# Hybrid decoder layer on eight cores: 1/rms applied after the projections, and a new table of landing slots for the weights

### What is the reference?

```python
u = rms_norm(x, norm1_g)                       # x * rsqrt(mean(x*x) + EPS) * g
z = u @ w_in                                   # 1024 -> 2560: q, k, v, xl, gl
q, k = partial_rope(q), partial_rope(k)
attn = dilated_attention(q, k, v)              # 8 heads of 64
xc = conv_b + sum(pad(xl)[:, j:j+S] * conv_w[j] for j in range(4))
r, i = sigmoid(xc @ w_r + b_r), sigmoid(xc @ w_i + b_i)
log_a = -8 * r * softplus(-lam)
h_lru = scan(a=exp(log_a), b=sqrt(-expm1(2*log_a)) * i * xc)
lru = gelu(gl) * h_lru
h = x + concat(rms_norm(attn, attn_out_g), rms_norm(lru, lru_out_g)) @ w_out
f = square(relu(rms_norm(h, norm2_g) @ w_mlp_up))      # 1024 -> 4096
out = rms_norm(h + f @ w_mlp_down, final_g)            # 4096 -> 1024
```

### What does the change do?

- The raw rows of x are turned as soon as they land. VectorE multiplies the turned tile by the gain (now per partition) into `u_full`, from which the high and low halves are taken. 1/rms is applied later: as ScalarE's scale when k, q/gl and v are evacuated, and for xl by VectorE with `row_scale`, which two new matmuls (`spread_scales`) lay across the partitions. The loads of the broadcast gain (0.5 MB) and of the pad mask (0.25 MB) are gone; the scan is restarted at a sequence's start by zeros that GpSimd writes into `decay_a`.
- Low halves overwrite the raw weights; high halves go to slots of their own. 18 slots of 1.05 MB: 11 free ones, 3 in the memory of `xs` and `u_full`, 4 in that of `u`.
- `conv_in`, `hidden`, `gate_r`, `gate_i`, `decay_a` hold two blocks instead of four; recurrence(c) and gate_output(c) come between the blocks, and block c+2 waits for output c. The fourth tap of the convolution goes from VectorE to ScalarE, the evacuation of xl from ScalarE to VectorE.
- xl's units are cut by columns, so blocks 0 and 1 need one unit only. The splits of k come in three and two pieces, that of v after xl block 1. There are 8 warming matmuls instead of 14.

```diff
+FREE_SLOTS, START_SLOTS, U_SLOTS = 11, 3, 4
+X0, U0 = FREE_SLOTS, FREE_SLOTS + START_SLOTS
+FRONT_SLOTS = (0, 2, 4, 5, 6, 7, 8, 10, X0 + 1, X0 + 2, 0, 1, 2, 3)
+MLP_SLOTS = (4, 5, 6, 7, 10, X0, U0, U0 + 1, U0 + 2, U0 + 3, X0 + 1, 8, X0 + 2, 9, 0, 1, 2, 3)
+HI_SLOTS = {UNIT_K: 1, UNIT_K + 1: 3, UNIT_XL: 9, UNIT_XL + 1: X0, UNIT_V: 8, UNIT_V + 1: 9}
...
                 if k >= ring:
                     sp.wait_ge(mlp_used, k - ring + 1)
...
+                elif k < 3:
+                    sp.wait_ge(qg_used, k + 1)
+                elif k == 3:
+                    sp.wait_ge(step_done, STEP_Q + 1)
+                elif k < 7:
+                    sp.wait_ge(step_done, STEP_V)
+                elif k < 10:
+                    sp.wait_ge(step_done, STEP_V + slot - U0)
+                elif k < 14:
                     sp.wait_ge(step_done, STEPS)
                 else:
-                    sp.wait_ge(step_done, STEP_V)
+                    sp.wait_ge(out_used, slot + 1)
...
             load_x(ROW_ORDER[0])
-            sp.dma_start(gain[:, :], norm1_g.to_broadcast([P, D_MODEL])).then_inc(gain_in, 16)
             load(UNIT_K)
...
-            load(UNIT_QG)
-            load(UNIT_QG + 1)
-            sp.wait_ge(lo_done, 2)
-            load(UNIT_QG + 2)
-            sp.wait_ge(lo_done, 4)
-            load(UNIT_QG + 3)
-            sp.wait_ge(row_normed, TILES)
-            load(UNIT_XL)
-            load(UNIT_XL + 1)
+            for q in range(4):
+                load(UNIT_QG + q)
             for q in range(2):
-                sp.wait_ge(qg_used, q + 1)
-                load(UNIT_V + q)
-            sp.wait_ge(qg_used, 3)
-            load(UNIT_OUT)
-            sp.wait_ge(step_done, STEP_Q + 1)
-            load(UNIT_OUT + 1)
-            for q in range(2):
-                sp.wait_ge(lo_done, 2 * (5 + q))
-                load(UNIT_OUT + 2 + q)
-            for k in range(6):
+                load(UNIT_XL + q)
+            sp.wait_ge(rows_turned, TILES + 1)
+            sp.wait_ge(sq_done, TILES)
+            load(UNIT_V)
+            sp.wait_ge(u_ready, TILES + 1)
+            load(UNIT_V + 1)
+            sp.wait_ge(step_done, STEP_Q)
+            for q in range(4):
+                load(UNIT_OUT + q)
+            for k in range(9):
                 load_mlp(k)
...
@@ gpsimd @@
-            pool.dma_start(mask[:, :], pad_mask).then_inc(mask_in, 16)
...
-            for c in range(CB):
-                pool.tensor_scalar(hidden[:, c, :], mask[:, :], params[...], None, ALU.mult).then_inc(mask_bias, 1)
...
+                pool.tensor_tensor(starts, starts, bias8[:, KEYS:].rearrange("p (t e) -> p t e", e=2), ALU.mult).then_inc(restarted, 1)
...
@@ tensor @@
             def turn_rows(n):
-                pe.wait_ge(row_normed, n + 1)
+                pe.wait_ge(x_in[t], 16)
...
+            def spread_scales():
+                pe.wait_ge(rstd_ready, TILES)
+                pe.wait_ge(gained, TILES)
+                pe.matmul(bank(OWN_SPREAD, 1), sel[OWN:P, :], rstd[OWN:P, TILES - 1:TILES], start=True, stop=True).then_inc(own_spread, 1)
+                pe.wait_ge(diag_ready, TILES)
+                pe.matmul(bank(SCALE_SPREAD), ones[:, :], scale_diag[...], start=True, stop=True).then_inc(scale_spread, 1)
...
-            keep_warm(2, 14)
+            keep_warm(2, 8)
             for kt in range(KEY_TILES):
                 keys(kt)
+            spread_scales()
             own_input()
             lru_input(0)
...
             turn_keys(0)
             turn_keys(1)
+            turn_keys(2)
+            turn_own()
             lru_input(1)
             gates(0)
-            turn_keys(2)
-            turn_own()
             lru_input(2)
...
@@ scalar @@
+            def last_tap(c):
+                act.wait_ge(xl_evac, c + 1)
+                if c >= 2:
+                    act.wait_ge(y_done, c - 1)
+                act.activation(hidden[:, c % 2, :], conv_in[:, c % 2, CONV_WIDTH - 1:], ACT.Identity, bias=..., scale=...).then_inc(tap_done, 1)
...
             gate_tanh(0)
             decays(0)
+            act.wait_ge(gl_arg_ready, 1)
+            act.activation(gl_sq[:, :], gl_arg[:, :], ACT.Tanh, scale=(2.0 / np.pi) ** 0.5).then_inc(gl_tanh, 1)
+            split_hi(UNIT_V + 1)
+            root(0)
+            last_tap(2)
...
@@ vector @@
+            def gain_blocks(n, kbs, count):
+                dve.wait_ge(rows_turned, count)
+                dve.tensor_tensor(u_full[:, n % 2, kbs, :], turned[:, kbs, :], gain[:, kbs, :], ALU.mult).then_inc(gained, 1)
...
+            def evacuate_lru(c):
+                dve.wait_ge(step_done, STEP_XL + c + 1)
...
+                dve.tensor_tensor(dst, bank((STEP_XL + c) % 4)..., row_scale..., ALU.mult).then_inc(xl_evac, 1)
...
+            split_lo(UNIT_V + 1)
+            recurrence(0)
+            gate_output(0)
+            evacuate_lru(2)
+            conv(2)
...
-            for c in range(CB):
-                recurrence(c)
-                gate_output(c)
```

More of the change, by code:

```diff
@@ L60, in raw_uses, with pieces_before, pieces_to, layer_kernel @@
     return sum(raw_slot(m) == raw_slot(n) for m in range(n))
-def layer_kernel(nc, x_rows, x_own, w_stream, params_in, gate_w_in, norm1_g, final_g,
-                 eye_sel, bias_table, rope_table, pad_mask, out):
+def pieces_before(n):
+    return sum(len(SPLIT_PIECES[m]) for m in SPLIT_PIECES if m < n)
+def pieces_to(n, quarter):
+    return pieces_before(n) + next(k + 1 for k in range(4) if sum(SPLIT_PIECES[n][:k + 1]) > quarter)
+def layer_kernel(nc, x_rows, x_own, w_stream, params_in, gate_w_in, final_g,
+                 eye_sel, bias_table, rope_table, out):
     f32, f32r = mybir.dt.float32, mybir.dt.float32r
@@ L84, in place @@
             return given
-        raw = [sb(f"raw{s}", [P, UNIT]) for s in range(RAW_OWN)]
         consts = sb("consts", [P, 2 * P])
@@ L117, in layer_kernel @@
[L117 to L138, removed]
+        qg_rows, u_own, prob_t, u2, h_part = place("own", 3 * WIDTH, [("qg_rows", [P, WIDTH]), ("u_own", [P, KB, OWN])],
+                                                   [("prob_t", [P, PAIRS, KEY_TILES, P])], [("u2", [P, KB, OWN]), ("h_part", [P, COLS])])
@@ new lines, in layer_kernel @@
+        q_bd = sb("q_bd", [P, PAIRS, P])
+        gate_w = sb("gate_w", [P, 2, CB, P])
+        row_squares, scale_diag, values = place("values", KEY_TILES * WIDTH, [("row_squares", [P, D_MODEL]), ("scale_diag", [P, TILES, P])],
+                                                [("values", [P, KEY_TILES, WIDTH])])
+        gl_sq = sb("gl_sq", [P, CB * OWN])
+        gl_arg = sb("gl_arg", [P, CB * OWN])
+        conv_in, hidden, gate_r, gate_i, decay_a, f, z_rows, h, y, y_out, squares = place(
+            "recurrence", 2 * (5 * SEQ + CONV_WIDTH - 1),
+            [("conv_in", [P, 2, SEQ + CONV_WIDTH - 1]), ("hidden", [P, 2, SEQ]), ("gate_r", [P, 2, SEQ]), ("gate_i", [P, 2, SEQ]),
+             ("decay_a", [P, 2, SEQ])],
+            [("f", [P, PANEL_PAIRS, CB, 2, OWN]), ("z_rows", [P, 2, COLS]), ("h", [P, COLS]), ("y", [P, COLS]), ("y_out", [P, COLS]),
+             ("squares", [P, COLS])])
@@ new lines, in layer_kernel @@
+        raw, split = [], []
+        for s in range(FREE_SLOTS):
+            as_raw, as_split = place(f"free{s}", UNIT, [(f"raw{s}", [P, UNIT])], [(f"split{s}", [P, UNIT], f32r)])
+            raw.append(as_raw)
+            split.append(as_split)
+        xs, u_full, *tenants = place("start", START_SLOTS * UNIT, [("xs", [P, TILES, D_MODEL]), ("u_full", [P, 2, KB, P])],
+                                     [(f"raw{X0 + k}", [P, UNIT]) for k in range(START_SLOTS)],
+                                     [(f"split{X0 + k}", [P, UNIT], f32r) for k in range(START_SLOTS)])
@@ L140, in layer_kernel @@
+        raw += tenants[:START_SLOTS]
+        split += tenants[START_SLOTS:]
+        u, *tenants = place("columns", U_SLOTS * UNIT, [("u", [P, TILES, 2, KB, P], f32r)],
+                            [(f"raw{U0 + t}", [P, UNIT]) for t in range(U_SLOTS)])
+        raw += tenants
         banks = [ctx.enter_context(nc.psum_tensor(f"ps{n}", [P, 2 * COLS], f32)) for n in range(4)]
@@ L185, in wait_raw, with hi_lo, pieces @@
             eng.wait_ge(raw_in[raw_slot(n)], 16 * (raw_uses(n) + 1))
+        def hi_lo(n):
+            return split[HI_SLOTS[n]], split[raw_slot(n)]
+        def pieces(n):
+            at = 0
+            for k, quarters in enumerate(SPLIT_PIECES[n]):
+                yield k, slice(at * COLS, (at + quarters) * COLS)
+                at += quarters
         block = ctx.enter_context(nc.Block())
@@ L253, in _ @@
                   .then_inc(final_gain_in, 16)
-            for k in range(6, UNITS - UNIT_MLP):
+            for k in range(9, UNITS - UNIT_MLP):
                 load_mlp(k)
@@ L321, in _ @@
             rope_tile(qg_rows[0:OWN, :], KEY_TILES, OWN)
+            pool.wait_ge(bias_in, 16)
+            for c in range(CB):
+                pool.wait_ge(a_sq_done, c + 1)
```

(158 more changed lines are left out.)

221 lines of the change are left out of this document (112 added, 109 removed).

### What does the profiler show before the change?

The page is one execution under the profiler, slowest core; times in us unless marked ns, Lnnn a source line. Parts: engine busy times, 40 slices in busy tenths (PEclk is TensorE's granted clock), DMA queues, the critical chain, the costliest instruction groups (busy, mean ns, idle before and its releaser), DMA issues.

```text
span 192.2 us, 1941 instructions; the slowest of 8 cores (187.8 to 192.2 us)
## 1 busy us (share of the span) xinstructions
PE 165.1 (86%) x766; PEld 96.1 (50%) x766; DVE 67.7 (35%) x112; ACT 57.7 (30%) x89; POOL 31.5 (16%) x48
## 2 busy tenths in 40 slices
PE   7479999998987999999998979999999685767660
PEld 7479888535865867768884423333332121121210
DVE  0038743837694958773693130000000000000021
ACT  2249632246613375819723010120020011010011
POOL 1101470999950000000001101000000000000001
PEclk9957999999999999999999999999999999999998
DMA  5999999999995000899967999999999999999912
GB/s 147 221 341 344 344 346 317 301 312 290 329 324 242 2 0 0 240 281 286 331 228 223 334 331 346 336 344 346 334 346 344 356 344 358 324 331 341 320 78 55
DMA packets 8568, 52.97 MB, mean 276 GB/s; under 512 B 1136, under 2 KB 1264, under 8 KB 2800
## 3 DMA queue, kind: packets, MB, share of 16 engines
q1 hardware_dynamic: 7872, 51.51, 81.3%
q0 software_dynamic: 320, 1.05, 1.7%
q10 hardware_dynamic: 368, 0.29, 0.5%
HBM read 52.58 MB, written 0.26 MB: 275 GB/s over the span
## 4 chain that ended last, share of the span: by engine, by line
issue 38%; PE 37%; DMA 9%; DVE 8%; ACT 5%; POOLq 0%; POOL 0%; SPq 0%; ACTq 0%; DVEq 0%
PE ps L343 7%; PE ps L338 6%; PE ps L336 6%; PE ps L337 6%; DMA raw<-w_stream_dram 5%; DMA gain<-norm_g_dram 4%; PE ps L541 3%; DVE hidden L872 3%; PE ps L355 2%; PE ps L419 2%; PE ps L420 2%; DVE hidden L850 2%; DVE gate_i L871 1%; PE ps L446 1%; PE ps L472 1%
## 5 line engine op out<-in xcount | busy, mean ns | idle before, releaser
L343 PE MATMUL ps<-raw,f 128*64 128x512 f32 x64 | 29.9, 599 | 6.7 <-DMA raw<-w_stream_dram 6.7
L343 PE MATMUL ps<-raw,u 128*64 128x512 f32 x64 | 29.3, 598 | 4.8 <-DMA raw<-w_stream_dram 4.3
L344 PE MATMUL ps<-raw,f 128*64 128x512 f32 x64 | 29.9, 600 | 0.0
L344 PE MATMUL ps<-raw,u 128*64 128x512 f32 x64 | 29.3, 599 | 0.0
L276 POOL TENSOR_TENSOR rstd<-mean_sq,minus_half 128x1 f32<-128x1 f32 x8 | 5.3, 667 | 130.8 <-DVE mean_sq L908 130.5
L991 DVE TENSOR_TENSOR y<-ps,h 128x512 f32<-128x512 f32 x1 | 0.7, 692 | 68.3 <-PE ps L344 68.3
L343 PEld LDWEIGHTS ps<-raw,f 128*64 128x64 f32 x64 | 7.9, 136 | 27.3 <-issue 15.7
L336 PE MATMUL ps<-w_hi,u 128*128 128x512 f32 x48 | 19.9, 415 | 0.0
L343 PEld LDWEIGHTS ps<-raw,u 128*64 128x64 f32 x64 | 8.1, 136 | 21.9 <-issue 15.8
L338 PE MATMUL ps<-w_hi,u 128*128 128x512 f32 x48 | 18.8, 392 | 0.0
L337 PE MATMUL ps<-w_lo,u 128*128 128x512 f32 x48 | 18.7, 390 | 0.0
(11 more groups left out here) (131 smaller groups left out, 248.4 us busy)
## 6 DMA issues: line engine op xcount, KB each, us to landing
raw<-w_stream_dram SPq DMA_DIRECT2D x45, 1024.0 KB, 17.9
xs<-x_rows_dram SPq DMA_DIRECT2D x4, 512.0 KB, 13.1
raw<-w_stream_dram SPq DMA_DIRECT2D x2, 512.0 KB, 30.9
gain<-norm_g_dram SPq DMA_DIRECT2D x1, 512.0 KB, 8.1
gate_w<-gate_w_dram POOLq DMA_DIRECT2D x1, 512.0 KB, 9.6
mask<-pad_mask_dram POOLq DMA_DIRECT2D x1, 256.0 KB, 8.4
xo<-x_own_dram SPq DMA_DIRECT2D x1, 256.0 KB, 3.1
final_gain<-final_g_dram SPq DMA_DIRECT2D x2, 128.0 KB, 4.9
```

Source lines behind the costliest of these rows:

```text
L343: pe.matmul(dst[0:OWN, :], act, weights[:, first_col:first_col + COLS], start=first, stop=last)
L344: return pe.matmul(dst[OWN:P, :], act, weights[:, first_col + COLS:first_col + 2 * COLS], start=first, stop=last)
```

### How fast was the old version?

| | |
|---|---|
| median of 3 runs | 195.92 us (193.58 to 197.2) |
| profiled execution | 194.27 us; span 192.2 us on the slowest core (187.8 to 192.2 over the eight) |
| busy: PE, PEld, DVE, ACT, POOL | 165.1, 96.1, 67.7, 57.7, 31.5 us |
| moved by DMA | 52.97 MB, 276 GB/s on average |
| granted TensorE clock | 0.978 over the span, 0.61 from 10.7 to 18 us |

### Did it help?

The kernel now needs 5.2% more time.

The changed kernel took 205.89 us (205.39 to 211.86), the kernel before 195.63 us: 1.0515 times the time before, interval 1.0381 to 1.0649. It is 5% slower. Two more runs took 203.84 and 207.49 us.

What follows compares the result with a forecast made beforehand. TensorE was taken to bound the kernel up to 113 us, then the weight stream in the MLP. 9.5 + 2 + 2.2 - 2 = about 11.5 us off 195.9 gave 184.5 us, range 179.5 to 190.5.

Steps and rivals of the forecast that it cites:

- The forecast's largest term: MLP: nearly all of the 11.0 us that TensorE waits for weights goes, about 9.5 us.
- The last weight lands near 172 us, and TensorE becomes the limit of the MLP.: Weight stream: about 52.2 MB takes 153 us, plus start of 3 us and gaps of about 9 and 7 us.
- The MLP loses about 9.5 us of its 11.0 us of waits for weights.: MLP: four units land before the last xl block and 0.75 MB is dropped, so about 9.5 us of waits go.
- The front gets 2 us shorter at its start, less 1 us for the matmuls that spread the scales.: Front: first turn no longer waits for the gain, counted as 2 us off; spreading matmuls cost 1 us.
- The wait of 2.2 us ahead of the first gates goes.: Front, ahead of the first gates: TensorE's wait should go, 2.2 us off.
- About 1 us of new waits from the two-deep buffers.: Recurrence: shorter buffers add about 1 us of new waits.
- the strongest way to a slower kernel: Last three gates: xl blocks wait for scans, 4 us stall each, 12 us, about 197 us; slower by over 2%: 0.07.

### Why the prediction missed: the front grew by 13 us, the last weight landed no earlier, and the clock fell in the MLP

The forecast was 184.5 us (179.5 to 190.5), faster; measured were 205.9 us against 195.6, 1.05 times.

**The main cause** of the slower time is one order of work on two engines. TensorE's order was changed so that the third tile of keys and the own rows are turned ahead of xl block 1; VectorE's order still had the first convolution ahead of the copies of the keys. TensorE idled for 3.8 us at 54 us, on every core, and this cost far more than 3.8 us. With only those two calls of VectorE swapped the kernel took 195.4 us, 10.5 us less than the changed kernel and 1.003 times the kernel before.

The 10.5 us have two parts, seen in the spans of the profiled runs. The slowest core that kept the full clock in the MLP had a span of 199.1 us in the changed kernel and the slowest core of the swapped one 193.3 us: 5.8 us by the later front (the wait itself, and half clocks behind it and at the last gates). The other 4.5 us, up to 203.6 us, are the granted clock of 0.81 at which pairs of cores ran the MLP: on the slowest core it took 70.5 us there. With the wait kept but filled with 15 warming matmuls the slowest core's MLP took 63.7 us, and that kernel took 198.0 us, 7.9 us below the changed one. The pairs aren't the whole of it: the one run of the changed kernel without such a pair still took 203.8 us, and no trace of it was kept.

The fall in the MLP comes some 75 us after the idle stretch. A pair of cores at a mean clock of 0.92 or less was seen in 10 of 14 runs of the three kernels that have the stretch (the changed one, and the ones with four blocks and with the early units held), and in none of 14 runs of the two that have it removed or filled and are otherwise the changed kernel. In the comparison made on one chip it is 5 of 8 against 0 of 10; the four runs with the stretch filled were on another. It was seen in 2 of 10 with the stretch removed and the start warmed as well, and in 2 of 26 of the kernel before. So it goes with the stretch, but the stretch isn't its only occasion, and why it acts so late isn't shown.

**Why nothing was gained even so.** The forecast's largest term, 9.5 us, rested on a weight stream that ends near 172 us. With the order of VectorE put right, so that the 3.8 us are gone and no core is at 0.81, the last weight still landed at 185.5 us, against 184.5 us in the kernel before, and the last matmul came 1.2 us behind it in both. This is the step of the forecast that failed whatever the order.

**Step by step.**

- "The last weight lands near 172 us, and TensorE becomes the limit of the MLP." It landed at 190.2 us in the changed kernel. The four early units were there: by 77 us 22.0 MB had been moved against 18.6. But the next units wait for the last xl block and the v tiles, which came later than before: from 77 to 113.3 us the stream moved at 145 GB/s against 280, and the lead was gone. The working was also too short by itself: for the kernel before, 52.97 MB at 340 GB/s, a start of 3 us and its gap of 15 us give about 174 us (an estimate), where 184.5 us was measured. TensorE was the limit only on the cores at 0.81. On the cores at full clock the last matmul ended 1.1 to 1.3 us behind the last weight, and they waited 3.2 to 5.4 us for weights.
- "The MLP loses about 9.5 us of its 11.0 us of waits for weights." With the gap filled and the clock full, the MLP took 63.7 us instead of 72.4, 8.7 us less, with 4.2 us of waits. The size is near by luck: the MLP began 12.8 us later, and the stream's end moved by 4.1 us only. The four units landing early weren't what did it: with these held back until the last xl block the waits on the cores at full clock were 4.7 us on average, against 4.6. That the waits themselves are worth their time was shown in the kernel before: with lighter last units it took 181.6 us, 0.93 times.
- "The front gets 2 us shorter at its start, less 1 us for the matmuls that spread the scales." It got 4.0 us longer: the own rows' matmuls began at 40.6 us, not 36.7, and 1.3 us of this are the spreading matmuls. The turned tile now needs the parameters for its gain, and these landed at 10.8 us; the split of the k units followed, TensorE waited 6.1 us in three pieces, and its clock halved meanwhile. More warming matmuls there, on top of the swap, ended that stage 2.5 us earlier; the time was 194.4 us, 1.0 us lower, which the scatter of the runs doesn't set apart from nothing.
- "The wait of 2.2 us ahead of the first gates goes." It did, and so did 0.9 us ahead of the first xl block; the 3.8 us for the keys took their place. The forecast had put the new order at nothing: it had read the two engines' new orders one by one, not against each other.
- "About 1 us of new waits from the two-deep buffers." From scan to scan takes 12.9 us, in which two table loads of 1.28 us stand, and TensorE waited 5.6 us in three pieces. With four blocks and the roots at the end again these waits were gone and the front was 6.4 us shorter; but the memory for this was three landing slots, and 12.3 us of waits for weights came back (203.0 and 203.3 us in the two runs without a pair at a low clock). The forecast had named this loop as the strongest way to a slower kernel, at 12 us and about 197 us in all. The loop was real at half that price; what made the kernel slower was mostly something else.
- The forecast let the MLP be bounded by TensorE and priced it at full clock. It didn't ask what clock that would be. The Trainium skill (TensorE: Matmul & The Clock Gate, "Seeing it yourself") names a limiter that takes a die to 13/16 of the clock when three of its cores run dense matmuls. The level agrees with the 0.81 here. The condition doesn't: two cores of each die fell while their neighbours stayed at 1.0, nearly as busy (54.1 of 59 us on core 3), and the kernel before with lighter last units ran its dense MLP on all eight cores at 1.0.

The sum as measured, on the slowest core, for the end of the last matmul: front +13.2 us (4.0 keys stage; 9.3 from there to the MLP), MLP at full clock -8.7, clock +6.8, together +11.3 us (185.7 to 197.0). The first two terms aren't free of each other: the later the MLP begins, the fewer weights it waits for.

### What carries over to other kernels?

When one engine's order of work is changed, walk through the order of each engine that frees its banks over the same stretch: an evacuation left behind one convolution cost 5% here. Ask of a weight stream when its last unit lands, and try the same working on the kernel whose time is known: units that land early gain nothing if the ones behind them wait for a stage that has become later (the last weight at 185.5 us against 184.5). Price an idle stretch of TensorE with the clock behind it, on all cores, and look at the granted clock core by core; where a wait can't be removed, filling it with matmuls that nobody reads can give back more than the wait itself (7.9 us for one of 3.8, though those four runs were made on another chip than most of the others). A ring that is two deep has a period, the sum of every step from one reuse to the next across all engines, table loads included; compare it with the pace of the engine that it feeds.

### What did the runs show of the hardware that was not expected?

- The granted clock of 0.81 came in pairs of neighbouring cores (0 and 1, 4 and 5 in the profiled run of the changed kernel, from 130 to 131 us to the end of the MLP). By the mean clocks it was cores 6 and 7 in three runs with the early units held.
- On one chip a pair at a low mean clock came in 5 of 8 runs of kernels with a common idle stretch of 3.8 us some 75 us earlier and in none of 10 runs without it. It didn't follow from unbroken matmuls alone.
- With that stretch filled by matmuls, the half clock at 95 to 98 us, seen on all eight cores of the changed kernel, was on none, though the waits ahead of it (4.3 us for the gates, 1.3 us for the scores) stood as they were.
- A matmul of the MLP took 599 ns at full clock and, on a core at 0.81, 689 to 700 ns on average.
